# First load whole, x in two transfers of four blocks, both B tiles split ahead of x (hybrid SSD, attention and pooling trunk on 8 cores)

## The chip, the cores and the metric

The kernel runs on the 8 cores of one Trainium2 chip. Each core computes 64 of the 512 tokens and reads for that a window of all earlier tokens; the cores exchange nothing. The metric is the device time in microseconds of the slowest core. The same program runs on every core, so each core streams all of the weights from HBM.

## The reference, cut to what matters

One layer of a streaming encoder. With x of 512 tokens by 1024 features, all in float32:

```
h    = rmsnorm(x, norm1_w)
proj = h @ w_in            # columns: gates 3*1024 | z 1024 | xBC 1024+256+256 | dt 16 | q 512 | k 128 | v 128 | pool 512
y_ssd  = mamba2_ssd(z, conv4(xBC), dt)      # needs xs and B of all earlier tokens
y_att  = sliding_window_attention(q, k, v)
y_pool = causal_pooling(u)
merged = sum over branches of sigmoid(gate) * (y @ w_up)
x = x + merged @ w_out
x = x + square(relu(rmsnorm(x) @ w_mlp_in)) @ w_mlp_out
return rmsnorm(x, final_norm_w)
```

The first product that a core computes is the one for B: the 256 columns "b" of w_in (two tiles of 128 features) against the normalised window of 512 tokens.

## The kernel before, in words

Weights come as a stream of loads of 1 MB (128 partitions by 2048 floats, a row of 8 KB for each partition), issued by SyncE in the order of `STREAM` into eleven ring buffers and later six more (`ring`, `more`). Before SyncE issues a load into a buffer it waits until the load that lay there has been used: until the low half of a split was made (`lo_ready`), or until TensorE has gone past its matmuls (`light_used`, `split_used`). So SyncE runs ahead of TensorE by as many loads as there are buffers.

x comes feature-major, `x_raw[p, k, t]`: eight blocks k of 128 features by 512 tokens, 2 KB for each partition and block. In HBM a partition's eight blocks lie one behind the other.

Products that need all tokens are computed in float32 from two parts. ScalarE copies a half load, called a unit, to `w_parts[..., 0, ...]` in a rounded type (`hi(unit)`, L903), VectorE subtracts that from the original (`lo(unit)`, L1115). There are three buffers for split units (`SPLITS = 3`). Of x, ScalarE makes the high part `xh` (L942) and the squares (L938), VectorE the low part `xl` (L1162) and the running sum of squares (L1154 to L1158). TensorE then does three matmuls for one tile and one block: hi with xh, hi with xl, lo with xh (L505 to L507 in `feature_k`).

The first load holds the two B tiles, each with its eight blocks of 128 by 128. SyncE brings it in two transfers (`load_b`, L408). The first holds blocks 0 to 3 of both tiles, the second blocks 4 to 7, in rows of 2 KB, two for each partition. So unit 0 is the first four blocks of both tiles, and unit 1 the last four. x comes in six transfers of 1, 1, 2, 2, 1 and 1 blocks (`X_PARTS`, L385). On SyncE's queue the order is: B blocks 0 to 3, x0, x1, x2 to 3, B blocks 4 to 7, x4 to 5, x6, x7, and then the loads of the stream (L402).

The three compute engines then walk over k. ScalarE does `hi(0)`, and for each k `xh` and the squares of the block before, with `hi(1)` behind k = 3. VectorE does `lo(0)`, and for each k `xl` and the sum, with `lo(1)` behind k = 3. TensorE first does 34 matmuls of ones (L537) and then, for each k, six matmuls, three for each of the tiles. Behind that come the sums of squares over partitions (L551, L553), dt (L560), and the rest of the layer. GpSimd waits for all transfers of x ahead of `x_own` (L440) and issues small DMAs of constants.

Behind the projections TensorE goes through the gates and branches, the state and the output projection, and then through the MLP (L484 for up, L850 for down), which reads 32 MB of weights. The last two loads come in four pieces each (L422).

Of the kernel before, what the change touches and what calls it, by code (L numbers as in the profile page):

```python
# [25 lines left out]
P = 128  # L26
# [38 lines left out]


N_CONST = 6
X_PARTS = [(0, 1), (1, 2), (2, 4), (4, 6), (6, 7), (7, 8)]

GATE_OF = {("att", 0): 0, ("att", 1): 1, ("pool", 0): 2, ("pool", 1): 3, ("ssd", 0): 4, ("ssd", 1): 5}  # L70

# [130 lines left out]
def build(nc, xw, xtok, wstream, wdt, vecs, grps, rows, nfrow, relb, onehot, poolw, eye, later, upto, tokmask, kmask, rcnt,  # L202
          out):
    with ExitStack() as ctx:
# [118 lines left out]
        def sem(name):  # L323
            return ctx.enter_context(nc.semaphore(name))

        def sems(*names):
            return [sem(n) for n in names]
# [4 lines left out]
        acc_free = sems("acc_free0", "acc_free1")  # L332

        x_loaded = [sem(f"x_loaded{n}") for n in range(len(X_PARTS))]
        first_loaded, window_half_used = sems("first_loaded", "window_half_used")
        vec_loaded, wdt_loaded, eye_loaded, const_loaded, rel_loaded, x_kept, bias_loaded, last_loaded, pool_loaded = sems(
            "vec_loaded", "wdt_loaded", "eye_loaded", "const_loaded", "rel_loaded", "x_kept", "bias_loaded", "last_loaded", "pool_loaded")

# [42 lines left out]
        @block.sync  # L381
        def _(sp):
            def load_x(n):
                part = slice(*X_PARTS[n])
                sp.dma_start(x_raw[:, part, :], xw[:, part, :]).then_inc(x_loaded[n], 16)  # L385

            def load_w(n):
                freed = FREED[n]
                if freed == AFTER_XS5:
                    sp.wait_ge(split_used, UNIT_OF["xs", 5] + 1)  # L390
                elif freed == AFTER_ATT:
                    sp.wait_ge(att_o, 1)
                elif freed == AFTER_HALF:
                    sp.wait_ge(window_half_used, 1)
                elif freed == AFTER_ALL:
                    sp.wait_ge(split_used, len(UNITS))
                elif freed in SPLIT_LOADS:
                    sp.wait_ge(lo_ready, max(i for i, u in enumerate(UNITS) if u[0] == freed) + 1)
                elif freed is not None:
                    sp.wait_ge(light_used, light_count(freed))  # L400
                if n < LOADS - 2:
                    sp.dma_start(slot(n), wstream[n]).then_inc(w_loaded[SLOT[n]], 16)  # L402


            def load_b(part, loaded):

                tiles_of = lambda a: a.rearrange("p (b k) -> p b k", b=B_TILES)
                sp.dma_start(tiles_of(ring[:, 0, part * D:(part + 1) * D]), tiles_of(wstream[0])[:, :, part * D // 2:(part + 1) * D // 2])\  # L408
                    .then_inc(loaded, 16)

            load_b(0, first_loaded)
            for n in range(3):
                load_x(n)
            load_b(1, w_loaded[0])
            for n in range(3, len(X_PARTS)):
                load_x(n)
            for n in STREAM[1:]:
                load_w(n)
            for block in range(4):
                part = slice(block * PANEL, (block + 1) * PANEL)  # L420
                for n in (LOADS - 2, LOADS - 1):
                    sp.dma_start(slot(n)[:, part], wstream[n, :, part]).then_inc(last_loads[block], 16)  # L422
            for c in range(2):
                sp.wait_ge(out_ready[0], 1)
                sp.wait_ge(out_ready[1], 1)
                sp.dma_start(out[:, c * PANEL:(c + 1) * PANEL], x3_n[c * OWN:(c + 1) * OWN, :]).then_inc(out_stored, 16)
            sp.wait_ge(out_stored, 32)
# [32 lines left out]
        def _(pe):  # L460
# [76 lines left out]
                pe.matmul(ps[:, DT_BANK, 0:P], ones[:], ones[:], start=True, stop=True)  # L537


            for k in range(KT):  # L540
                pe.wait_ge(xl_ready, k + 1)
                pe.wait_ge(lo_ready, U_B + k // 4 + 1)
                for b in range(B_TILES):
                    column = (4 * b + k % 4) * P
                    mm = feature_k(U_B + k // 4, b, k, column)
                if k % 4 == 3:
                    mm.then_inc(split_used, 1)

            pe.wait_ge(sum_ready, 1)
            for column, first in [(c, c * P) for c in range(TOK_TILES)] + [(R_MID0, T - BAND)]:  # L550
# [340 lines left out]
        def _(act):  # L891
            own = Order(act, act_own)

            def hi(unit):

                load, half = UNITS[unit]
                if unit == 0:
                    act.wait_ge(first_loaded, 16)
                else:
                    act.wait_ge(w_loaded[SLOT[load]], times_loaded(load))  # L900
                if unit >= SPLITS:
                    act.wait_ge(split_used, unit - SPLITS + 1)
                nc.scalar.copy(w_parts[:, unit % SPLITS, 0, :], slot(load)[:, half * D:(half + 1) * D]).then_inc(hi_ready, 1)  # L903
# [26 lines left out]
            act.wait_ge(set_ready, 1)  # L930
            nc.scalar.activation(std[:, R_ANY:R_ANY + 1], eps[:], ACT.Sqrt)
            hi(0)
            act.wait_ge(vec_loaded, 16)

            def square(k):
# [4 lines left out]
            for k in range(KT):  # L940
# [2 lines left out]
                    .then_inc(xh_ready, 1)  # L943
                if k >= 1:
                    square(k - 1)
                if k == 3:
                    hi(1)
            square(KT - 1)
            hi(2)
            hi(3)  # L950
# [157 lines left out]
        def _(dve):  # L1108
# [38 lines left out]
            dve.wait_ge(wdt_loaded, 16)  # L1147
            dve.tensor_tensor(wdt_n[:, :, 0:HEADS], wdt_raw[:], spread(vec, V_N1, [[1, KT], [0, HEADS]]), ALU.mult).then_inc(wdt_ready, 1)
            lo(0)

            def add_squares(k):
                dve.wait_ge(sq_ready, k + 1)
# [7 lines left out]
            for k in range(KT):  # L1160
# [2 lines left out]
                                         in1=xh[:, k, :].bitcast(F32), op0=ALU.mult, op1=ALU.subtract).then_inc(xl_ready, 1)  # L1163
                if k >= 1:
                    add_squares(k - 1)
                if k == 3:
                    lo(1)
            add_squares(KT - 1)
            lo(2)
            dve.wait_ge(eye_loaded, 16)  # L1170
# [331 lines left out]
```

## Time and profile before

| | us |
|---|---|
| device time, median of 2 runs | 255.37 (255.33 to 255.41) |
| device time of the profiled execution | 255.7 |
| span of its slowest core (6) | 253.9 |
| spans of the eight cores | 248.4 to 253.9 |
| TensorE busy on core 6 | 231.6 (91%) |
| DMA: bytes moved, mean rate | 78.06 MB, 307 GB/s |

The profiled execution took 1.8 us more than the span of its slowest core. The span runs from the first to the last instruction. Times in the rows below are microseconds from the start of the span of the core named.

### The profile page before, as it was taken

Reading aid. Unit: us, or ns where it says so; the run is one execution under the profiler, and the core shown is the slowest. Engines: PE = TensorE matmul, PEld = TensorE weight load, DVE = VectorE, ACT = ScalarE, POOL = GpSimd, SP = SyncE. Lnnn points to the kernel's source line nnn. Section 1 sums busy time; section 2 is a strip of 40 time slices with the busy share of each in tenths; the row PEclk is TensorE's granted clock in tenths of the full one; section 3 lists DMA queues with packets and bytes.
Section 4 is the critical chain, followed back from the end, with each engine's and each line's share of the span. In section 5 each row is a group of like instructions: output and inputs, shape, how many; then the busy total and the mean of one; then the engine's idle time right before and its main releaser. Section 6 shows DMA issues by size and latency. Waiting matters only on the chain.

```text
span 253.9 us, 3087 instructions; the slowest of 8 cores (248.4 to 253.9 us)
## 1 busy us (share of the span) xinstructions
PE 231.6 (91%) x1234; PEld 131.1 (52%) x1234; DVE 102.4 (40%) x179; ACT 74.6 (29%) x129; POOL 12.8 (5%) x27
## 2 busy tenths in 40 slices
PE   7899999999999999999999999999999856556990
PEld 7877587884664867457834445663333212112320
DVE  0399757797876057651544274211110100010003
ACT  2488374734185254221121433003000000000002
POOL 5006230000000000000000000000000000000000
PEclk9999999999999999999999999999999999999798
DMA  6999999999999999999999999999999999999801
GB/s 97 257 360 304 318 277 262 381 306 323 339 342 342 338 339 343 336 341 329 338 346 317 323 318 352 330 343 336 312 341 346 333 338 346 336 333 338 263 31 41
DMA packets 13566, 78.06 MB, mean 307 GB/s; under 512 B 2000, under 2 KB 2128, under 8 KB 4848
## 3 DMA queue, kind: packets, MB, share of 16 engines
q1 hardware_dynamic: 12512, 76.81, 90.7%
q0 software_dynamic: 752, 0.93, 2.9%
q8 instruction: 10, 0.16, 0.3%
q10 hardware_dynamic: 288, 0.11, 0.2%
q14 instruction: 4, 0.03, 0.0%
HBM read 77.20 MB, written 0.26 MB: 305 GB/s over the span
## 4 chain that ended last, share of the span: by engine, by line
PE 75%; DMA 19%; DVE 2%; ACT 1%; SPq 1%; issue 0%; DVEq 0%
PE ps L484 26%; DMA ring<-wstream 15%; PE ps L850 7%; PE ps L505 7%; PE ps L507 6%; PE ps L506 6%; DMA x_raw<-xw 4%; PE ps L699 3%; PE ps L471 2%; PE ps L472 2%; PE ps L473 2%; PE ps L588 1%; PE ps L688 1%; PE ps L836 1%; DVE xl L1162 1%; PE ps L560 1%
## 5 line engine op out<-in xcount | busy, mean ns | idle before, releaser
L505 PE MATMUL ps<-xh,w_parts 128*128 128x512 f32 x80 | 32.3, 403 | 1.3 <-DVE xl L1162 1.3
L850 PE MATMUL ps<-ring,hid_t 128*64 128x512 f32 x88 | 26.8, 626 | 7.1 <-DMA ring<-wstream 4.8
L507 PE MATMUL ps<-xh,w_parts 128*128 128x512 f32 x80 | 31.2, 391 | 0.0
L506 PE MATMUL ps<-xl,w_parts 128*128 128x512 f32 x80 | 31.2, 390 | 0.0
L484 PE MATMUL ps<-ring,h_t 128*64 128x512 f32 x88 | 25.2, 595 | 5.0 <-DMA more<-wstream 3.1
L484 PE MATMUL ps<-ring,xn 128*64 128x512 f32 x120 | 29.1, 597 | 0.0
L1115 DVE TENSOR_TENSOR w_parts<-ring,w_parts 128x1024 fp32r<-128x1024 f32 x18 | 21.9, 1223 | 11.2 <-ACT w_parts L903 11.1
L1127 DVE SCALAR_TENSOR_TENSOR cacc<-pre,vec,cacc 128x512 f32<-128x512 f32 x30 | 22.4, 751 | 7.2 <-ACT cacc L914 6.5
L903 ACT CAST w_parts<-ring 128x1024 fp32r<-128x1024 f32 x18 | 18.7, 1043 | 17.7 <-DMA ring<-wstream 14.5
L1382 DVE TENSOR_SCALAR hid_tok<-ps 128x512 f32<-128x512 f32 x4 | 2.8, 692 | 46.6 <-PE ps L484 46.6
L1096 ACT ACTIVATE hid_t<-ps 128x512 f32<-128x512 f32 x4 | 2.4, 597 | 62.4 <-PE ps L836 62.4
L505 PEld LDWEIGHTS ps<-xh,w_parts 128*128 128x128 f32 x80 | 15.0, 188 | 7.0 <-DVE xl L1162 2.7
L850 PEld LDWEIGHTS ps<-ring,hid_t 128*64 128x64 f32 x88 | 7.6, 141 | 20.7 <-issue 20.7
L484 PEld LDWEIGHTS ps<-ring,xn 128*64 128x64 f32 x120 | 8.6, 137 | 16.0 <-issue 15.9
L507 PEld LDWEIGHTS ps<-xh,w_parts 128*128 128x128 f32 x80 | 15.0, 188 | 3.3
L506 PEld LDWEIGHTS ps<-xl,w_parts 128*128 128x128 f32 x80 | 15.0, 188 | 2.8
L484 PEld LDWEIGHTS ps<-ring,h_t 128*64 128x64 f32 x88 | 7.8, 137 | 16.2 <-issue 16.2
L850 PE MATMUL ps<-more,hid_t 128*64 128x512 f32 x40 | 14.5, 595 | 1.1 <-DMA more<-wstream 1.1
L1121 DVE TENSOR_TENSOR pre<-ps,rinv 128x512 f32<-128x512 f32 x10 | 6.8, 688 | 20.5 <-PE ps L507 19.2
L484 PE MATMUL ps<-more,h_t 128*64 128x512 f32 x40 | 14.7, 595 | 0.0
L914 ACT ACTIVATE cacc<-pre,vec 128x512 f32<-128x512 f32 x10 | 8.0, 811 | 13.9 <-DVE pre L1121 13.9
L537 PE MATMUL ps<-ones 128*128 128x128 f32 x68 | 10.3, 328 | 1.4 <-DVE pre L1144 1.4
(254 smaller groups left out, 300.7 us busy)
## 6 DMA issues: line engine op xcount, KB each, us to landing
ring<-wstream SPq DMA_DIRECT2D x54, 1024.0 KB, 24.9
more<-wstream SPq DMA_DIRECT2D x14, 1024.0 KB, 21.8
ring<-wstream SPq DMA_DIRECT2D x2, 512.0 KB, 9.5
x_raw<-xw SPq DMA_DIRECT2D x4, 256.0 KB, 10.0
x_raw<-xw SPq DMA_DIRECT2D x2, 512.0 KB, 11.0
ring<-wstream SPq DMA_DIRECT2D x4, 256.0 KB, 18.7
more<-wstream SPq DMA_DIRECT2D x4, 256.0 KB, 22.1
bias<-relv_sb POOLq DMA_DIRECT2D x8, 48.0 KB, 9.1
```

What stands on the lines that cost most here:

```text
L484: mm = pe.matmul(ps[c * OWN:(c + 1) * OWN, bank, 0:width], x_of(k), slot(load)[:, at:at + width], start=(k == first), stop=(k == last))
L505: pe.matmul(ps[:, acc % 2, :], hi, xh[:, k, :], start=(k == 0), stop=False)
L506: pe.matmul(ps[:, acc % 2, :], hi, xl[:, k, :], start=False, stop=False)
L507: return pe.matmul(ps[:, acc % 2, :], lo, xh[:, k, :], start=False, stop=(k == KT - 1))
L537: pe.matmul(ps[:, DT_BANK, 0:P], ones[:], ones[:], start=True, stop=True)
L699: pe.matmul(ps[:, 4 + g, :], btok[0:rows_n, n % 2, :], xwd[0:rows_n, n % 2, :], start=(c == 0), stop=(c == TOK_TILES - 1)).then_inc(state_ ...
L850: mm = pe.matmul(ps[c * OWN:(c + 1) * OWN, MLP_BANK, :], hid_t[:, n // 2 % 2, block, own_side], slot(load)[:, block * PANEL:(block + 1) * ...
L903: nc.scalar.copy(w_parts[:, unit % SPLITS, 0, :], slot(load)[:, half * D:(half + 1) * D]).then_inc(hi_ready, 1)
L914: nc.scalar.activation(cacc[:, n % 2, :], pre[:, n % 2, HALO:], ACT.Identity, bias=vec[:, V_CB + tile:V_CB + tile + 1], scale=vec[:, V_CW ...
L1115: dve.tensor_tensor(w_parts[:, unit % SPLITS, 1, :], slot(load)[:, half * D:(half + 1) * D], w_parts[:, unit % SPLITS, 0, :].bitcast(F32), ...
L1121: dve.tensor_tensor(pre[:, n % 2, HALO:], ps[:, acc % 2, :], rinv[:], ALU.mult).then_inc(acc_free[acc % 2], 1)
L1127: ins = dve.scalar_tensor_tensor(out=cacc[:, n % 2, :], in0=pre[:, n % 2, tap:tap + T], scalar=vec[:, V_CW + TAPS * tile + tap:V_CW + TAPS ...
```

## The change

The first load comes as one transfer in its own layout, a row of 8 KB for each partition, and counts on `w_loaded[0]` as every other load. x comes in two transfers of four blocks each, in rows of 8 KB. With the whole layout unit 0 is all of B tile 0 and unit 1 all of tile 1. TensorE therefore waits for both split units ahead of the first block, and gives both buffers back at the last block. ScalarE makes `hi(1)` behind `hi(0)`, VectorE `lo(1)` behind `lo(0)`, both ahead of x. The matmuls, their number and their order over k and tile stay as they were.

```
-X_PARTS = [(0, 1), (1, 2), (2, 4), (4, 6), (6, 7), (7, 8)]
+X_PARTS = [(0, 4), (4, 8)]
...
-        first_loaded, window_half_used = sems("first_loaded", "window_half_used")
+        window_half_used = sem("window_half_used")
...
-            def load_b(part, loaded):
-
-                tiles_of = lambda a: a.rearrange("p (b k) -> p b k", b=B_TILES)
-                sp.dma_start(tiles_of(ring[:, 0, part * D:(part + 1) * D]), tiles_of(wstream[0])[:, :, part * D // 2:(part + 1) * D // 2])\
-                    .then_inc(loaded, 16)
-
-            load_b(0, first_loaded)
-            for n in range(3):
-                load_x(n)
-            load_b(1, w_loaded[0])
-            for n in range(3, len(X_PARTS)):
+            sp.dma_start(ring[:, 0, :], wstream[0]).then_inc(w_loaded[0], 16)
+            for n in range(len(X_PARTS)):
                 load_x(n)
...
+            pe.wait_ge(lo_ready, U_B + B_TILES)
             for k in range(KT):
                 pe.wait_ge(xl_ready, k + 1)
-                pe.wait_ge(lo_ready, U_B + k // 4 + 1)
                 for b in range(B_TILES):
-                    column = (4 * b + k % 4) * P
-                    mm = feature_k(U_B + k // 4, b, k, column)
-                if k % 4 == 3:
-                    mm.then_inc(split_used, 1)
+                    mm = feature_k(U_B + b, b, k, k * P)
+                    if k == KT - 1:
+                        mm.then_inc(split_used, 1)
...
-                if unit == 0:
-                    act.wait_ge(first_loaded, 16)
-                else:
-                    act.wait_ge(w_loaded[SLOT[load]], times_loaded(load))
+                act.wait_ge(w_loaded[SLOT[load]], times_loaded(load))
...
             hi(0)
+            hi(1)
             act.wait_ge(vec_loaded, 16)
...
-                if k == 3:
-                    hi(1)
...
             lo(0)
+            lo(1)
...
-                if k == 3:
-                    lo(1)
```

## Rows read from the trace of the kernel before

**Rows 1.** Spans and mean granted clock of cores.
```profile
core 3: 250.6 us, clock 0.987
...
core 6: 253.9 us, clock 0.990
```

**Rows 2.** The page's slices of 6.35 us: DMA rate.
```profile
GB/s 97 257 360 304 318 277 262 381 306 323 339 342 342 338 339 343 336 341 329 338 346 317 323 318 352 330 343 336 312 341 346 333 338 346 336 333 338 263 31 41
```

**Rows 3.** What TensorE waited for, 26 to 200 us, then 200 to 249 us.
```profile
PE ps L699 <- DVE xwd L1305: 0.2, 1, 0.2
...
PE ps L850 <- DMA ring<-wstream: 4.8, 2, 2.7
PE ps L850 <- DMA more<-wstream: 3.4, 2, 2.3
PE ps L484 <- DMA more<-wstream: 3.1, 1, 3.1
PE ps L484 <- DMA ring<-wstream: 1.9, 1, 1.9
```

**Rows 4.** The chain that ended last, a matmul and from 197 us: start, length, what.
```profile
19.28 0.23 PE ps L506
...
197.42 36.98 DMA ring<-wstream
...
238.55 8.88 PE ps L850 x40
```

**Rows 5.** Stretches of core 6: engines' busy time, PEclk, DMA share, GB/s.
```profile
2.00:4.00 2.00, 2.00 (x11) 2.00 (x11) 0.00 (x0) 1.12 (x2) 2.00 (x5) 1.00 0.94 109
...
8.00:10.00 2.00, 2.00 (x21) 2.00 (x20) 0.77 (x2) 1.04 (x1) 0.00 (x0) 1.00 0.94 168
10.00:12.00 2.00, 1.70 (x16) 1.51 (x14) 0.83 (x2) 0.90 (x2) 0.00 (x0) 1.00 1.01 384
...
156.00:236.00 80.00, 66.76 (x378) 27.26 (x376) 7.31 (x16) 4.77 (x9) 0.00 (x0) 1.00 1.00 337
```

**Rows 6.** Second B transfer, issued at 3.06 us: its size, issue to landing.
```profile
ring<-wstream SPq DMA_DIRECT2D x1, 512.0 KB, 11.4
```

**Rows 7.** Timeline: first xh, first matmul, hi(1), lo(1), x_own, L551, reciprocal.
```profile
11.04 1.51 ACT L942 ACTIVATE xh<-x_raw,vec 128x512 fp32r<-128x512 f32 x2 [1.67 <-DMA x_raw<-xw]
...
12.60 0.50 PE L505 MATMUL ps<-xh,w_parts 128*128 128x512 f32 x1 [0.90 <-DVE xl L1162]
...
15.51 1.04 ACT L903 CAST w_parts<-ring 128x1024 fp32r<-128x1024 f32 x1
...
16.82 1.22 DVE L1115 TENSOR_TENSOR w_parts<-ring,w_parts 128x1024 fp32r<-128x1024 f32 x1
...
18.66 1.15 POOL L440 COPY x_own<-x_raw 128x512 f32<-128x512 f32 x1 [14.30 <-DMA x_raw<-xw]
...
24.67 1.17 PE L551 MATMUL ps<-ones,msum 128*128 128x1 f32 x10
...
26.81 0.19 DVE L1175 RECIPROCAL rtok<-std 128x6 f32<-128x6 f32 x1
```

**Rows 8.** VectorE's two steps per block: durations in ns, min, median, max.
```profile
L1162 DVE SCALAR_TENSOR_TENSOR xl<-x_raw,vec,xh x8: 750/752/980, 11.8 to 22.4; 128x512 fp32r<-128x512 f32 x8
...
L1156 DVE TENSOR_TENSOR msum<-msum,sq x6: 680/684/686, 14.7 to 23.0; 128x512 f32<-128x512 f32 x6
```

**Rows 9.** DMA queue of SyncE, 0 to 151.1 us: moved, and the whole loads issued.
```profile
q1 hardware_dynamic: 7360, 46.56, 93.0%
...
ring<-wstream SPq DMA_DIRECT2D x37, 1024.0 KB, 23.8
more<-wstream SPq DMA_DIRECT2D x6, 1024.0 KB, 18.5
```

**Rows 10.** The same of core 3, 0 to 152.8 us: moved.
```profile
q1 hardware_dynamic: 7452, 47.23, 93.3%
```

**Rows 11.** A stretch of the MLP on core 6, columns as in rows 5.
```profile
235.30:238.70 3.40, 3.40 (x12) 1.24 (x10) 0.00 (x0) 0.11 (x1) 0.00 (x0) 0.50 0.93 296
```

## The prediction

> **What bounds the kernel now.** I read four views, in this order. First the slices of the page. From the fourth on, the DMA rate is near 330 GB/s nearly to the end, with some slices lower near the start [rows 2]. The stretch from 156 to 236 us gives 337 GB/s at a DMA share of 1.00 [rows 5]. Second, who waits for whom on TensorE: from 26 to 200 us it waits 0.2 us in all. From 200 us on it waits 4.8 + 3.4 + 3.1 + 1.9 = 13.2 us, all of it for weights [rows 3]. Third, the chain that ended last: it leaves TensorE at 197.4 us, follows the stream of weights for 37.0 us, and comes back to TensorE at 234.4 us [rows 4]. So TensorE catches up with the stream at about 200 us, and the stream sets the end. Fourth, the first 20 us. There the stream is slow: in four stretches of 2 us from 2 to 10 us the first has 109 GB/s and the last 168, with a mean of 145, and from 10 us on it is 384 [rows 5].
>
> From this follow two rules for the sum. A stream that is g earlier moves the end by g. A TensorE that is e later at B is absorbed by the 13.2 us of waiting, but only as long as the stream keeps running. The stream needs free buffers, and TensorE frees them. So I look for the place where SyncE's lead is smallest. Up to 151.1 us SyncE had issued 43 whole loads [rows 9] and the 3.15 MB of B and x: 43 times 1.0486 MB and 3.15 MB are 48.24 MB. Its queue had moved 46.56 MB. So 1.68 MB were under way, 5.0 us at 337 GB/s, when the next buffer came free. On core 3 the same count is 48.24 less 47.23 MB, 1.01 MB or 3.0 us [rows 10]. From an issue to its first bytes I estimate 1.5 us, since the first transfer is issued at 0.74 us and the stretch from 2 us on moves bytes. Core 6 thus absorbs 5.0 less 1.5, 3.5 us, of e and g together. Beyond this every further microsecond of TensorE's lateness holds the stream up. Core 3 absorbs 1.5 us, but it ends 3.3 us ahead of core 6 [rows 1].
>
> **The change part by part.**
>
> *When x0 to x3 land.* TensorE's start needs 2.1 MB now (the whole first load and four blocks of x). Before it needed the first 0.79 MB, and its first `xh` ran at 11.04 us [rows 7]. Before, the first 2.1 MB ended with the second B transfer, and that landed at 3.06 + 11.4 = 14.5 us [rows 6]. This is the end of the range where rows of 8 KB run no faster than rows of 2 KB. The other end is the steady rate from the start: 2.1 MB at 337 GB/s are 6.2 us, from 2.2 us on, and I add 2 us by which landings trail: by 12 us 4 times 0.29 and 0.77 MB had been moved, so 2.1 MB at 12.4, and they had landed at 14.5. That gives 10.4 us. A start later than 14.5 us has no row that asks for it, since nothing is added to the queue ahead. For the choice: the slow stretch is the one in which rows of 2 KB flow. But the stretch from 10 us on runs at 384 GB/s with rows of 2 and 4 KB, more than the 337 of the 8 KB rows [rows 5]. So short rows alone don't make it slow, and I credit half. I take 13.3 us.
>
> The Trainium skill (DMA: Bandwidth & Descriptors, section Specifications) puts the smallest transfer for line rate at 512 B. By this a row of 2 KB is at full rate already, and longer rows gain nothing. The 384 GB/s agree with it, the 145 before don't refute it, as they may have another cause. What follows from it is rival C.
>
> *The stream.* If half of the rate comes back over the 8 us from 2 to 10 us, the mean goes from some 145 GB/s to some 190, which is 0.36 MB or g = 1.1 us. The ends are 0 (the same rate) and 337 less 145 GB/s over 8 us, 1.5 MB or 4.6 us. I take 1.0.
>
> *The product for B.* With both tiles split ahead, nothing stands between the blocks. VectorE sets the pace, 0.75 for `xl` and 0.68 for the sum [rows 8], with handing over 1.46 us for a block; TensorE needs 6 matmuls of 0.23 [rows 4], 1.39. From the landing: 0.72 for `xh`, 0.1 to hand over, 7 times 1.46, 0.75 for the last `xl`, 1.39 for its matmuls: 13.2 us to L551. Before it was 24.67 less 11.04, 13.6 us, with `hi(1)` (1.04) and `lo(1)` (1.22) in the middle [rows 7]. So L551 comes at 13.3 + 13.2 = 26.5 us, 1.8 late; at the ends, 23.6 (1.1 early) and 27.7 (3.0 late). x4 to x7 are needed 5.8 us behind x0, at 19.1 us. Before, all of x had landed by 18.66 [rows 7], so there is no second wait.
>
> *TensorE's clock.* The matmuls of ones end at about 11.7 us. The first product comes 1.6 us behind the landing, so TensorE is idle for 0.5 to 4.4 us, at my value for 3.2, where it was 0.9 before [rows 7]. In the MLP, after idle times of 2 to 3 us, the granted clock fell to 0.50, the lower of its two levels (1.2 GHz), for 3.4 us [rows 3, 11]. If this happens here, six matmuls take 2.8 instead of 1.39 us for that time, and TensorE falls 1.7 us behind. I take 0.9, half. So e = 1.8 + 0.9 = 2.7 us.
>
> *The splits ahead of x.* B lands whole at 1.05 MB, some 3 us ahead of x0 to x3. `hi(0)`, `hi(1)`, `lo(1)` take 1.04 + 1.04 + 1.22 = 3.3 us. At worst `xl(0)` waits 0.4 us for `lo(1)`. I take nothing, as the ones hide it; if the transfers land closer together it costs up to 1 us of e. Behind `lo(1)` on VectorE stands `xl(0)`, behind `hi(1)` on ScalarE `xh(0)`.
>
> *Later buffers.* Both are given back at the end of the product, not one at k = 3. `hi(3)` waits for that, then `lo(3)` on VectorE: 1.04 + 1.22 = 2.3 us behind the end of B. The reciprocal behind it on VectorE came 2.1 us behind L551 before [rows 7]. So it costs 0.2 us of VectorE, which TensorE doesn't see as it has dt and its other small products to do. If that cover were gone, it would cost 0.2 us.
>
> *SyncE and GpSimd.* Three transfers in place of eight are issued sooner, and with them the loads behind. They queue behind x on the same rings, so nothing overtakes and the cost is 0. GpSimd's copy waits for all of x as before, and its six constants go out behind it, long before they are needed.
>
> **The sum.** On core 6 the end moves by -g or by e - 3.5, whichever is later: -1.0 or 2.7 - 3.5 = -0.8. So -0.8 us. Core 3 moves by e - 1.5 = +1.2 to 251.8 us and stays below. The spans vary among cores by more than this, and a slowest core that gains leaves another as the slowest, so I take -0.5: 255.7 - 0.5 = 255.2 us by the profiled execution, which stood 0.3 above the median of 255.37. My forecast is 255.2 us. A measurement of this kernel can tell some 2%, 5.1 us, from no change; this is no change by that bound.
>
> **The rivals.**
>
> A, faster: the long rows bring nearly the whole rate. The slow stretch holds just the rows of 2 KB, which speaks for it; the 384 GB/s speak against it. Then g = 3.0, landing at 11.2 us, e = -0.3, and the end moves by -3.0 less the unevenness of the cores, -2.7: 252.9 us. At the very end, g = 4.6, it is 251.
>
> B, slower: SyncE runs dry at 151 us. TensorE starts late (landing at 14.5, e = 3.0), the clock falls in full (+1.7) and the split stands in the way (+0.8). Then e is 5.5, and the stream, with no gain, is held up on core 6 by 5.5 - 3.5 = 2.0 us, and on core 3 by 4.0 to 254.6 us. The time is 257.7 us. It decides from e over 3.5 us on. For it speaks that TensorE from 26 to 200 us has no slack, so that the lateness arrives at 151 us in full; against it, that it needs three bad values at once. If a load then comes late for the state's buffers too, 260.
>
> C, the change doesn't do what it says: the rate of the first 10 us hangs on something else, and rows of 8 KB run at 150 GB/s too. g = 0, landing at 14.5, e = 3.0 + 0.9 = 3.9, so the end moves by +0.4: 256.1 us.
>
> **How the numbers follow.** The forecast 0.40, A 0.25, B 0.15, C 0.20. The range leaves out half of A's far side and the far end of B: 252.5 to 258.0 us. Of the chances by 2% (below 250.3, above 260.5), faster gets 0.03, the far end of A; slower 0.04, the far end of B; the rest, 0.93, is no change.
>
> **What would show it.** The landing of the first x transfer, by the first `xh` (13.3; A 11.2, C 14.5). The rate from 2 to 10 us (190 GB/s; A over 270, C 145). The start of L551 (27.4 with the clock). The granted clock at the first product. The bytes under way ahead of the issue near 151 us (1.68 MB before, about 0.5 now), and the rate from 140 to 160 us: below 300 GB/s it is B. TensorE's waits for weights from 200 us on, 13.2 us before, should shrink by about 3 us with no change at the end. The forecast is wrong if the stream isn't what ends last, or if the order of landings isn't that of issues.

## The result, and the profile after

The changed kernel took 258.49 us (median of 11 executions, 256.86 to 260.47) against 255.67 us for the kernel before beside it (median of 10, 255.23 to 256.43). The ratio is 1.0114, with a 95% interval of [1.0075, 1.0152]: 1.1% slower. This is within the 2% bound, but the interval excludes no change. The forecast was 255.2 us with a range of 252.5 to 258.0, so the time lies outside the range, and the sign is wrong. Comparisons leave out executions in which one die ran at a lower clock than the other, which leaves three of experiment 7, whose profile is read on cores 0 to 3, and two of experiment 9, too few for an interval.

The profiled execution took 260.34 us. Its slowest core is again core 6, and answers to [rows 1]:

```profile
core 4: 250.7 us, clock 0.982
...
core 6: 258.6 us, clock 0.968
```

**The page's slices** of 6.46 us, DMA rate, as [rows 2]:

```profile
GB/s 156 287 320 297 346 326 273 266 386 297 327 333 326 338 324 345 336 219 266 336 308 319 318 335 304 305 335 341 330 342 342 340 331 332 343 340 338 215 114 41
```

The first two slices rose from 97 and 257 to 156 and 287. In the middle, slices 18 and 19 (110 to 123 us) have 219 and 266, where the kernel before has 341 and 329. So the loss becomes visible there, some 90 us behind the place that was changed.

**The first 26 us on core 6**, in stretches (columns as [rows 5]):

```profile
2.00:4.00 2.00, 2.00 (x11) 2.00 (x11) 0.00 (x0) 1.15 (x2) 2.00 (x5) 1.00 0.94 237
4.00:6.00 2.00, 2.00 (x12) 2.00 (x10) 0.00 (x0) 0.00 (x0) 0.35 (x1) 1.00 1.03 235
6.00:8.00 2.00, 2.00 (x18) 2.00 (x18) 0.00 (x0) 0.00 (x0) 0.00 (x0) 1.00 0.84 228
8.00:10.00 2.00, 2.00 (x20) 2.00 (x20) 0.00 (x0) 1.93 (x2) 0.00 (x0) 1.00 0.96 284
...
18.00:22.00 4.00, 4.00 (x10) 3.14 (x11) 3.89 (x7) 4.00 (x8) 3.40 (x7) 0.50 1.00 350
22.00:26.00 4.00, 4.00 (x16) 3.25 (x15) 3.93 (x6) 2.53 (x4) 0.00 (x0) 0.83 1.01 259
```

From 2 to 10 us the mean is 246 GB/s (before 145). Core 6 is one of the four cores that were slowest there before (cores 0, 3, 4 and 6 had 145 to 157, the others 226 to 242); over all eight the mean went from 192 to 257. But from 16.6 us on, 1.3 us ahead of the product, the granted clock is 0.50 for 6.8 us.

**The timeline of the same time** (start, length, what, idle time before and its releaser; answers to [rows 7]):

```profile
8.07 1.99 ACT L890 CAST w_parts<-ring 128x1024 fp32r<-128x1024 f32 x2 [4.90 <-DMA ring<-wstream]
14.31 1.33 ACT L930 ACTIVATE xh<-x_raw,vec 128x512 fp32r<-128x512 f32 x2 [4.25 <-DMA x_raw<-xw]
14.53 0.29 DVE L1134 TENSOR_TENSOR wdt_n<-wdt_raw,vec 128x128 f32<-128x128 f32 x1 [13.23 <-DMA wdt_raw<-wdt]
14.74 2.35 DVE L1101 TENSOR_TENSOR w_parts<-ring,w_parts 128x1024 fp32r<-128x1024 f32 x2
...
17.01 1.76 DVE L1149 SCALAR_TENSOR_TENSOR xl<-x_raw,vec,xh 128x512 fp32r<-128x512 f32 x2
...
17.90 0.77 PE L496 MATMUL ps<-xh,w_parts 128*128 128x512 f32 x1 [6.33 <-DVE xl L1149]
...
31.47 1.17 PE L541 MATMUL ps<-ones,msum 128*128 128x1 f32 x10
```

ScalarE had both high parts of B by 10.06 us. VectorE could have made both low parts from then on, but did nothing until 14.53 us. Ahead of `lo(0)` in its program stands the multiplication of the dt weights by the norm vector (L1134, the same line is ahead of `lo(0)` in the kernel before), and it waited 13.2 us for `wdt`, a transfer of 64 KB on ScalarE's queue. That transfer landed 13.2 us after its issue, where it took 6.6 before. Only then came the two low parts, 2.35 us, and only then the first `xl`. So the low parts were not ahead of x at all. The end of the product, L541, is at 31.47 us, 6.8 us later than L551 before; over the eight cores the mean went from 24.0 to 29.8.

**The middle of the run.** First, what SyncE issued from 95 to 125 us, after and then before:

```profile
101.95 0.33 SPq L402 DMA_DIRECT2D ring<-wstream  x1
111.15 0.33 SPq L402 DMA_DIRECT2D more<-wstream  x1
111.53 9.95 SPq L402 DMA_DIRECT2D ring<-wstream  x5
```

```profile
95.14 0.33 SPq L402 DMA_DIRECT2D ring<-wstream  x1
104.34 0.33 SPq L402 DMA_DIRECT2D more<-wstream  x1
104.71 10.03 SPq L402 DMA_DIRECT2D ring<-wstream  x5
```

In both kernels SyncE waits some 9 us for TensorE here and then issues six loads. The whole pattern is 6.8 us later: the lateness of L541 arrived undiminished. Now the queue up to that issue, after (0 to 111.1 us) and before (0 to 104.3 us): packets, MB moved.

```profile
q1 hardware_dynamic: 4570, 33.29, 89.6%
```

```profile
q1 hardware_dynamic: 5230, 31.06, 89.9%
```

In both kernels 33.55 MB had been issued by then (after, as 32 transfers of 1.0486 MB). After, 33.29 MB had moved, so 0.26 MB were left under way; before, 31.06, so 2.49 MB. The stream ran dry. The stretches of core 6 show it:

```profile
100.00:108.00 8.00, 8.00 (x37) 6.21 (x36) 5.50 (x6) 4.22 (x6) 0.00 (x0) 1.00 1.00 337
108.00:112.00 4.00, 4.00 (x20) 2.63 (x20) 2.78 (x8) 0.95 (x2) 0.00 (x0) 1.00 0.66 260
112.00:116.00 4.00, 4.00 (x26) 2.05 (x23) 2.98 (x7) 0.81 (x1) 0.00 (x0) 1.00 0.68 242
116.00:120.00 4.00, 4.00 (x24) 1.66 (x22) 2.39 (x5) 0.95 (x3) 0.00 (x0) 1.00 0.97 242
```

The DMA share (last column but one) falls to 0.66, while TensorE stays busy throughout. The kernel before has 332, 344 and 346 GB/s in the last three stretches, with a share of 0.99 to 1.04. The missing bytes, (72 + 102 + 104) GB/s times 4 us, are 1.1 MB or 3.3 us of stream.

**TensorE's waits from 200 us on** (as [rows 3]):

```profile
PE ps L840 <- DMA ring<-wstream: 3.1, 1, 3.1
PE ps L475 <- DMA more<-wstream: 2.8, 1, 2.8
PE ps L840 <- DMA more<-wstream: 1.8, 3, 0.8
...
PE ps L475 <- DMA ring<-wstream: 1.3, 1, 1.3
```

They shrank from 13.2 to 9.0 us, by 4.2, while TensorE came 6.8 us later. From its matmuls at 193.5 us (before 186.7) to its end it was also busy for 49.4 us in place of 47.5, with a granted clock of 0.83 from 220 to 230 us (before 1.00). That makes 6.8 - 4.2 + 1.9 = 4.5 us, and the span of core 6 grew by 4.7. The bytes give the same from the stream's side. SyncE's queue up to 190 us, after and then before:

```profile
q1 hardware_dynamic: 7939, 57.85, 91.7%
```

```profile
q1 hardware_dynamic: 9141, 59.53, 94.2%
```

The stream is 1.68 MB behind, 5.0 us at 337 GB/s. It was 0.04 MB ahead at 108 us, 0.64 behind at 116 and 1.21 at 124, lost some more in a second dip (0.63 MB under way at 131.6 us, then 250 GB/s from 132 to 136) and near 160 us, and stays 1.6 to 1.8 MB behind from 165 to 235 us. So the whole loss of core 6 is the stream's, and it is complete by 165 us. The chain that ended last starts at the 64 KB transfer of `wdt` and reaches the end over the last piece of the stream:

```profile
1.18 13.23 DMA wdt_raw<-wdt
...
234.14 16.73 DMA more<-wstream
250.91 1.13 PE ps L840 x4
```

### The profile page after: what moved, and what is told of

It reads as the page before. It is cut to its first block, busy times and chain, and to the rows that moved or that the text cites. A ratio compares the mean times of both kernels' runs of the same rounds, so it can differ in the third digit from the quotient of the medians.

```text
span 258.6 us, 3073 instructions; the slowest of 8 cores (250.7 to 258.6 us)
## 1 busy us (share of the span) xinstructions
PE 235.3 (91%) x1234; PEld 133.3 (52%) x1234; DVE 102.2 (40%) x179; ACT 74.2 (29%) x129; POOL 12.4 (5%) x27
## 4 chain that ended last, share of the span: by engine, by line
PE 76%; DMA 12%; SPq 8%; DVE 2%; ACT 1%; issue 1%; ACTq 0%; DVEq 0%
PE ps L475 27%; SPq L413 8%; PE ps L496 8%; PE ps L498 7%; PE ps L497 7%; DMA more<-wstream 6%; DMA wdt_raw<-wdt 5%; PE ps L840 5%; PE ps L689 3%; PE ps L462 2%; PE ps L464 2%; PE ps L463 2%; PE ps L578 1%; PE ps L678 1%; DVE w_parts L1101 1%; PE ps L550 1%
## 5 line engine op out<-in xcount | busy, mean ns | idle before, releaser
L496 PE MATMUL ps<-xh,w_parts 128*128 128x512 f32 x80 | 33.1, 414 | 6.3 <-DVE xl L1149 6.3
L498 PE MATMUL ps<-xh,w_parts 128*128 128x512 f32 x80 | 32.2, 402 | 0.0
L497 PE MATMUL ps<-xl,w_parts 128*128 128x512 f32 x80 | 32.1, 402 | 0.0
L840 PE MATMUL ps<-ring,hid_t 128*64 128x512 f32 x88 | 27.4, 626 | 5.1 <-DMA ring<-wstream 3.1
L475 PE MATMUL ps<-ring,h_t 128*64 128x512 f32 x88 | 26.9, 616 | 4.1 <-DMA more<-wstream 2.8
L496 PEld LDWEIGHTS ps<-xh,w_parts 128*128 128x128 f32 x80 | 15.7, 196 | 11.2 <-DVE w_parts L1101 6.5
L498 PEld LDWEIGHTS ps<-xh,w_parts 128*128 128x128 f32 x80 | 15.6, 195 | 3.4
L497 PEld LDWEIGHTS ps<-xl,w_parts 128*128 128x128 f32 x80 | 15.7, 197 | 3.1
L475 PEld LDWEIGHTS ps<-ring,xn 128*64 128x64 f32 x120 | 8.6, 137 | 16.0 <-issue 15.9
L475 PE MATMUL ps<-more,h_t 128*64 128x512 f32 x40 | 16.4, 641 | 0.0
L1107 DVE TENSOR_TENSOR pre<-ps,rinv 128x512 f32<-128x512 f32 x10 | 6.8, 688 | 23.6 <-PE ps L498 22.0
L840 PE MATMUL ps<-more,hid_t 128*64 128x512 f32 x40 | 15.1, 597 | 0.0
## 6 DMA issues: line engine op xcount, KB each, us to landing
more<-wstream SPq DMA_DIRECT2D x14, 1024.0 KB, 14.5
x_raw<-xw SPq DMA_DIRECT2D x2, 1024.0 KB, 14.4
```

The lines of the kernel that those rows point to most:

```text
L475: mm = pe.matmul(ps[c * OWN:(c + 1) * OWN, bank, 0:width], x_of(k), slot(load)[:, at:at + width], start=(k == first), stop=(k == last))
L496: pe.matmul(ps[:, acc % 2, :], hi, xh[:, k, :], start=(k == 0), stop=False)
L497: pe.matmul(ps[:, acc % 2, :], hi, xl[:, k, :], start=False, stop=False)
L498: return pe.matmul(ps[:, acc % 2, :], lo, xh[:, k, :], start=False, stop=(k == KT - 1))
L840: mm = pe.matmul(ps[c * OWN:(c + 1) * OWN, MLP_BANK, :], hid_t[:, n // 2 % 2, block, own_side], slot(load)[:, block * PANEL:(block + 1) * ...
```

## The experiments

Theory 1: the transfers themselves gained, but TensorE is late at B, so it gives buffers back late, and the stream runs dry near 110 us. Theory 2, the rival: the long rows or their order cost the stream itself, and TensorE's lateness is harmless, as it waits for weights at the end anyway. The chips differ (the kernel before took 255.47 us on the one of the first four experiments, 252.01 and 251.7 on the two others, called the second and the third below), so each is read against the kernel before of its own chip.

**1. TensorE late, transfers untouched: the kernel before with 74 matmuls of ones.**

```
-            for _ in range(34):
+            for _ in range(74):
```

> The kernel before, its transfers and their order untouched, with 74 instead of 34 matmuls of ones ahead of the first product. 40 more at 0.22 us each keep TensorE busy until about 20.3 us, so its product for B starts about 7.7 us late, at full clock, and being no longer paced by VectorE it ends about 6.8 us late (L551 at 31 to 32 us instead of 24.7), as in the changed kernel. Theory 1 (lateness: buffers are given back late, the stream runs dry): the stream has a dip near 105 to 120 us, under 270 GB/s, and the time is 2 to 4 us over the kernel before. Theory 2 (the new transfers themselves cost the stream time, TensorE's lateness is absorbed by its 13 us of waits): the time stays within 0.7 us of the kernel before, with no dip.

Measured: 263.69 us, ratio 1.0331 [1.0301, 1.0361], 8.2 us slower. L551 came at a mean of 31.45 us. Core 6, stretches:

```profile
108.00:112.00 4.00, 4.00 (x20) 2.89 (x19) 2.30 (x3) 1.93 (x4) 0.00 (x0) 1.00 1.00 324
112.00:116.00 4.00, 4.00 (x19) 3.31 (x18) 3.01 (x4) 1.19 (x3) 0.00 (x0) 1.00 0.53 201
116.00:120.00 4.00, 4.00 (x19) 1.65 (x20) 3.33 (x10) 0.32 (x2) 0.00 (x0) 1.00 0.34 92
```

The same gap, deeper, without one transfer changed. Lateness alone makes such a loss. The size is a miss, twice the upper end of what was expected, and it is not clean: on this chip the granted clock averages 0.94 to 0.96, with spells at 0.81 (core 6, 74 to 78 us), so TensorE falls further behind on the way. From L551 on core 6 to the issue that follows the long wait it is 84.6 us here (32.6 to 117.2), where the first profile has 79.7 (24.7 to 104.3). No profile of the kernel before was taken on this chip.

**2. Only B whole: the changed kernel with the six x transfers of before. 3. Only x in two: the kernel before with two transfers of x, B still in halves.**

```
-X_PARTS = [(0, 4), (4, 8)]
+X_PARTS = [(0, 1), (1, 2), (2, 4), (4, 6), (6, 7), (7, 8)]
```

> The changed kernel with x in its six transfers of before, so only B comes whole, with both tiles split ahead of x. Theory 1: x0 lands at 0.26 MB behind B's 1.05 MB, near 10 us, but VectorE must still have wdt and then make both low halves (2.4 us) ahead of the first xl; L541 about 2 us late, at 26.5 us, the time within 0.8 us of the kernel before. Theory 2, with B's whole transfer as the cost: the time is 1.5 to 3 us over before.

```
-X_PARTS = [(0, 1), (1, 2), (2, 4), (4, 6), (6, 7), (7, 8)]
+X_PARTS = [(0, 4), (4, 8)]
...
             load_b(0, first_loaded)
-            for n in range(3):
-                load_x(n)
+            load_x(0)
             load_b(1, w_loaded[0])
-            for n in range(3, len(X_PARTS)):
+            for n in range(1, len(X_PARTS)):
```

> The kernel before with x in two transfers of four blocks and B still in two (order: B blocks 0 to 3, x0 to 3, B blocks 4 to 7, x4 to 7). The first product needs 1.57 MB. Theory 1: x lands near 12 to 13 us, L551 1 to 3 us late, the time within 1 us of the kernel before. Theory 2, with x in two transfers as the cost: 1.5 to 3 us over before.

Measured, second and then third: 258.27 us, ratio 1.0109 [1.0071, 1.0147], and 258.22 us, ratio 1.0144 [1.0093, 1.0196]. Both times are a miss for theory 1, which had expected them within 0.8 and 1 us of the kernel before, and lie where theory 2 had them. The changed kernel itself wasn't run on this chip. In the third L551 came at 24.2 to 26.9 us; in the second L541 spread from 23.1 to 29.4. As this chip's clock is lower in all of them, and differently so from core to core, their times can't say which part costs what. Their starts can. Core 6, second and then third experiment:

```profile
2.00:4.00 2.00, 2.00 (x11) 2.00 (x11) 0.00 (x0) 1.16 (x2) 2.00 (x5) 1.00 0.85 293
...
6.00:8.00 2.00, 2.00 (x14) 2.00 (x14) 0.00 (x0) 1.28 (x2) 0.00 (x0) 1.00 0.82 152
```

```profile
2.00:4.00 2.00, 2.00 (x11) 2.00 (x11) 0.00 (x0) 1.12 (x2) 2.00 (x5) 1.00 0.96 129
...
6.00:8.00 2.00, 2.00 (x18) 2.00 (x18) 0.00 (x1) 0.00 (x0) 0.00 (x0) 1.00 0.99 264
```

On this core the rate is high while rows of 8 KB flow, B in the second and x in the third, and low with rows of 2 KB. From 2 to 4 us the mean over the eight cores is 236 GB/s with B whole and 153 with B in rows of 2 KB (239 and 154 in the changed kernel and the one before). And `wdt` lands late, 7.4 to 11.1 us after its issue, with B whole, but at 5.1 to 6.7 us with x in two and B in halves: what delays it is the whole first load.

**4. The wait for `wdt` out of the way, and 58 matmuls of ones against the clock's fall.** Nothing of the computation is left out; the multiplication is made behind k = 5.

```
-            for _ in range(34):
+            for _ in range(58):
...
-            dve.wait_ge(wdt_loaded, 16)
-            dve.tensor_tensor(wdt_n[:, :, 0:HEADS], wdt_raw[:], spread(vec, V_N1, [[1, KT], [0, HEADS]]), ALU.mult).then_inc(wdt_ready, 1)
             lo(0)
             lo(1)
...
                 if k >= 1:
                     add_squares(k - 1)
+                if k == 5:
+                    dve.wait_ge(wdt_loaded, 16)
+                    dve.tensor_tensor(wdt_n[:, :, 0:HEADS], wdt_raw[:], spread(vec, V_N1, [[1, KT], [0, HEADS]]), ALU.mult).then_inc(wdt_ready, 1)
```

> The changed kernel with two of the three parts of TensorE's lateness taken away: the multiplication of wdt on VectorE, which waited for wdt to 14.5 us and held up both low halves, stands behind k = 5, and 58 instead of 34 matmuls of ones keep TensorE busy until the first product. Theory 1: first product at about 16.0 instead of 17.9 us and at full clock, L541 at about 27.7 instead of 31.5 us (3.0 late instead of 6.8), and the time falls by 1.5 to 3 us, to within 1 us of the kernel before. Theory 2: the transfers are the same, so the time stays 2 to 3 us over before.

Measured: 259.64 us, ratio 1.0185 [1.0129, 1.0241]. L541 came at 26.7 to 28.2 us, a mean of 27.6, as expected. But the time is over 4 us above the kernel before and not within 1: a miss. The ones of core 4 ended at 16.55 us, some 1.5 us behind the first `xl`, and took back a part of what the moved wait gave, but with L541 at the expected time this doesn't explain the miss. That 3.4 us of lateness cost over 4 us here fits the low clock of this chip; no run on it shows that.

**5 and 6. The kernel before and the changed kernel on a second chip.** No edit.

> The kernel before, unchanged, for a profile on the chip of the runs beside it. On the chip of the first four experiments the mean granted clock was 0.94 to 0.96 with stretches at 0.81, where the first profiles have 0.99. Theory 1: if this chip has such stretches too, SyncE's lead near 110 and 151 us is smaller than the 2.6 and 1.7 MB of the first profile, by about 0.34 MB for each microsecond that the lower clock costs TensorE up to there, and TensorE's waits for weights behind 200 us are shorter than 13 us. Theory 2: the lead and the waits are those of the first profile.

> The changed kernel, unchanged, to stand beside the others on one chip. Theory 1: L541 5 to 7 us late and 3 to 5 us over before, more than the 2.9 us of the first comparison if the granted clock is at 0.81 for a part of the time, since the lower clock has used up a part of the lead. Theory 2: 2 to 3 us over before on any chip.

Measured: 251.37 us in one execution (kernel before there: 252.01, median of 13), and, for the changed one, a ratio of 1.0162 [1.0103, 1.0221], 4.1 us slower (256.12 us). L551 was at a mean of 24.3, L541 at 29.2 us. The clock is 0.98 to 0.99 in the kernel before here, so the loss isn't a matter of the low clock of the chip before. Core 1 of the changed kernel:

```profile
108.00:112.00 4.00, 4.00 (x20) 1.78 (x21) 3.34 (x10) 0.32 (x2) 0.00 (x0) 1.00 0.29 121
```

Counting bytes issued and moved as above, the least lead of the kernel before near 151 us is 0.3 MB (core 0) to 1.3 MB on this chip, where the first profile has 1.1 to 1.8. Cores 0, 1 and 4 of the kernel before already fall short there. Core 0:

```profile
152.00:154.00 2.00, 2.00 (x12) 0.71 (x8) 0.65 (x2) 1.94 (x5) 0.00 (x0) 1.00 0.72 197
```

TensorE's waits for weights behind 195 us are also shorter, 6.3 to 9.7 us over the cores, against 8.8 to 13.2 in the first profile. So this chip has less slack than the first at nearly the same clock, and the changed kernel loses more on it.

**7. The kernel before with 57 matmuls of ones,** on the second chip (`range(34)` to `range(57)`).

> The kernel before with 57 instead of 34 matmuls of ones: the product for B starts about 4 us late at full clock and ends about 3 us late (L551 near 27.7 us); the transfers are those of before. Theory 1: between before and the kernel with 74 matmuls of ones, 1.5 to 4 us over before, by about the same amount as the kernels with new transfers whose L551 comes as late. Theory 2: within 0.7 us of before.

Measured: ratio 1.0059 [1.0017, 1.0101] from three executions (253.23, 253.34, 253.96 us), 1.5 us slower. L551 was 2.5 us late on cores 0 to 3 (27.2 against 24.7). Smaller lateness, smaller loss, again with the transfers untouched.

**8. Only the `wdt` multiplication moved,** in the changed kernel, with the 34 ones kept; the second part of the edit of experiment 4. Third chip, as are 10, 11 and 12.

> The changed kernel with only the multiplication of wdt moved behind k = 5 on VectorE, so that both low halves are made while x is still on its way. Transfers and the number of matmuls of ones are unchanged. The first xl should start about 0.8 us behind the first xh (at about 14 us) instead of 2.7 us behind. The clock is still at its lower level for 3.4 to 6.8 us. Theory 1: L541 comes about 2 us sooner than in the unchanged changed kernel, and with the slope so far (1.5 us for 3 us late, 4.1 us for 4.9 us late) the time falls by 1.5 to 3 us. Theory 2: no change against the changed kernel, within 0.7 us.

**12. The changed kernel on the third chip,** the partner of 8. No edit.

> The changed kernel, unchanged, beside the next three on one chip. Theory 1: L541 about 5 us late, 2.5 to 4.5 us over before. Theory 2: the same time; this run is the measure for the next two.

Measured: 254.19 us, ratio 1.0092 [1.0051, 1.0132], and for the unedited change 256.55 us, ratio 1.0186 [1.0131, 1.0241]. So one instruction in another place is worth 2.4 us, half of the loss. Core 4 of experiment 8, timeline:

```profile
8.01 1.99 ACT L890 CAST w_parts<-ring 128x1024 fp32r<-128x1024 f32 x2 [4.83 <-DMA ring<-wstream]
9.19 2.36 DVE L1101 TENSOR_TENSOR w_parts<-ring,w_parts 128x1024 fp32r<-128x1024 f32 x2 [7.89 <-ACT w_parts L890]
13.81 1.33 ACT L930 ACTIVATE xh<-x_raw,vec 128x512 fp32r<-128x512 f32 x2 [3.81 <-DMA x_raw<-xw]
14.57 1.41 DVE L1147 SCALAR_TENSOR_TENSOR xl<-x_raw,vec,xh 128x512 fp32r<-128x512 f32 x2 [3.01 <-ACT xh L930]
```

Now both low parts are done 2.3 us before x lands, as the prediction had it. L541 has a mean of 26.3 us instead of 28.9. Within one execution the cores order themselves by it. In experiment 12 core 2, with L541 at 26.49, and core 5, with 29.85, show at 108 us:

```profile
108.00:112.00 4.00, 4.00 (x29) 2.45 (x26) 3.05 (x6) 0.86 (x2) 0.00 (x0) 1.00 0.96 397
```

```profile
108.00:112.00 4.00, 4.00 (x19) 1.83 (x19) 3.27 (x10) 0.42 (x2) 0.00 (x0) 1.00 0.16 66
```

All eight cores of that execution, by the start of L541 (us), GB/s from 108 to 112 us, and span (us):

| core | 2 | 6 | 0 | 4 | 3 | 5 | 1 | 7 |
|---|---|---|---|---|---|---|---|---|
| L541 | 26.5 | 27.8 | 28.1 | 28.7 | 29.3 | 29.9 | 29.9 | 30.8 |
| GB/s | 397 | 342 | 299 | 260 | 125 | 66 | 135 | 98 |
| span | 248.1 | 249.7 | 249.4 | 250.2 | 253.3 | 252.4 | 254.7 | 253.1 |

The rate at 108 us falls from where L541 is some 28 us, 4 us behind the 24 of the kernel before, and the spans follow, if not in strict order.

**9. Rows of 4 KB, on the second chip: the kernel before, with the halves of B contiguous in HBM and x in four transfers of two blocks.**

```
-X_PARTS = [(0, 1), (1, 2), (2, 4), (4, 6), (6, 7), (7, 8)]
+X_PARTS = [(0, 2), (2, 4), (4, 6), (6, 8)]
...
+                half = slice(part * D, (part + 1) * D)
+                sp.dma_start(ring[:, 0, half], wstream[0][:, half]).then_inc(loaded, 16)
...
+    loads[0] = loads[0].reshape(P, B_TILES, 2, D // 2).transpose(0, 2, 1, 3).reshape(P, LOAD)
```

> The kernel before with rows of 4 KB: the first load is laid out so that each half (blocks 0 to 3 and 4 to 7 of both tiles) is contiguous for each partition, and x comes in four transfers of two blocks (order: B first half, x0 to 1, x2 to 3, B second half, x4 to 5, x6 to 7). The first product needs 1.05 MB instead of 0.79. If longer rows bring the early rate, 1.7 MB are moved 0.5 to 1 us sooner than before, x0 lands at about the same time as before, and L551 comes within 0.7 us of before. Theory 1: the time is that of before or up to 1 us less. Theory 2, by which any coarser transfer costs: 0.5 to 2 us over before.

Measured: 251.39 and 250.54 us, beside 252.01 before; no interval. L551 came at a mean of 23.6 us. Core 6, the first stretches:

```profile
2.00:4.00 2.00, 2.00 (x11) 2.00 (x11) 0.00 (x0) 1.16 (x2) 2.00 (x5) 1.00 0.91 261
...
8.00:10.00 2.00, 2.00 (x20) 2.00 (x19) 1.51 (x3) 1.85 (x3) 0.00 (x0) 1.00 0.90 299
```

From 2 to 10 us the mean over the eight cores is 247 GB/s, against 199 in the kernel before and 268 in the changed one on the same chip. So rows of 4 KB bring most of the early rate, and TensorE still starts on the first half of B. What they don't need is the whole 2.1 MB ahead of the first product.

**10. Experiment 8 with 52 matmuls of ones** (`range(34)` to `range(52)`).

> As the kernel with wdt moved, and 52 matmuls of ones, which end at about 15.4 us, near the time at which the first xl is ready (58 of them in the earlier run ended at 16.6 us, behind it). The clock stays at its upper level. Theory 1: L541 about 0.5 to 1 us sooner than with wdt moved alone, 2 to 3 us late in all, and 1 to 2 us over before, as the kernel before with 57 matmuls of ones. Theory 2: the time of the changed kernel.

Measured: 253.59 us, ratio 1.0073 [1.0043, 1.0104]. The clock didn't fall at the start on any core; core 4, from 14 us:

```profile
14.00:18.00 4.00, 4.00 (x26) 3.49 (x25) 3.90 (x7) 4.00 (x8) 2.55 (x5) 1.00 1.00 332
```

In experiment 8 the same stretch of core 4 has a clock of 0.62. But L541 stayed at a mean of 26.3 us, where 0.5 to 1 us less was expected: the ones ended at 15 us, a bit late, and the first product came at 14.9 to 15.9 us where it had come at 13.3 to 15.5. The intervals of 8 and 10 overlap, so what the clock is worth at the end isn't shown. What it costs the product for B is. From its first matmul to L541:

| cores | granted clock | us |
|---|---|---|
| all eight of experiment 10 | 1.00 throughout | 11.0 |
| 1, 2, 6 of experiment 8 | 1.00 throughout | 11.0 |
| 0, 3, 4, 5, 7 of experiment 8 | 0.50 for some 3.4 us | 12.4 to 12.6 |
| 0, 4, 5 of the changed kernel, first run | 0.50 for some 3.4 us | 12.4 to 12.6 |
| 1, 2, 3, 6, 7 of the same | 0.50 for some 6.8 us | 13.0 to 13.9 |

A fall of 3.4 us costs 1.4 to 1.6 us, one of 6.8 us costs 2.0 to 2.9.

**11. Rows of 4 KB with the `wdt` multiplication moved** (the edits of 9 and 8 together).

> The kernel with rows of 4 KB (B in two contiguous halves, x in four transfers of two blocks) and the multiplication of wdt moved behind k = 5, since with rows of 4 KB wdt lands at 8.5 to 10.5 us instead of 5 to 8 and holds up the first low half. Theory 1: the first product starts 0.5 to 1 us sooner than without the move, L551 0.5 to 1.5 us sooner than before, and the time is 0.3 to 1.5 us under before, because the stream, which sets the end, is some 0.3 to 0.5 MB ahead at 12 us. Theory 2: coarser transfers cost, 0 to 1.5 us over before.

Measured: 251.05 us, ratio 0.9977 [0.9945, 1.0009], L551 at a mean of 23.6 us, as without the move. It can't be told from the kernel before.

**What follows from all.** Lateness is the mean start of L541 or L551 over the cores read, less that of the kernel before; loss is from the ratio on the same chip. The third chip and the one of experiments 1 to 4 have no profile of the kernel before, so the 24.3 of the second stands in.

| kernel | chip | lateness | loss, us |
|---|---|---|---|
| rows of 4 KB, `wdt` moved (11) | third | -0.7 | -0.6 (not resolved) |
| before, rows of 4 KB (9) | second | -0.7 | -1.0 (no interval) |
| before, x in two (3) | of 1 to 4 | 1.4 | 3.7 |
| changed, x in six (2) | of 1 to 4 | 1.5 | 2.8 |
| changed, `wdt` moved, 52 ones (10) | third | 2.0 | 1.8 |
| changed, `wdt` moved (8) | third | 2.0 | 2.3 |
| before, 57 ones (7) | second | 2.5 | 1.5 |
| changed, `wdt` moved, 58 ones (4) | of 1 to 4 | 3.4 | 4.7 |
| changed (12) | third | 4.6 | 4.7 |
| changed (6) | second | 5.0 | 4.1 |
| changed, first run | its own | 5.8 | 2.9 |
| before, 74 ones (1) | of 1 to 4 | 7.2 | 8.5 |

Theory 1 stands: a lateness of TensorE with untouched transfers loses (1, 7), less lateness of the changed kernel loses less (8), and the dry stretch is on the cores that are late (12). Theory 2 isn't needed: transfers with rows of 4 KB and without lateness (9, 11) show no loss, and with rows of 8 KB a lateness of 2.0 us (10) costs 1.8 us, as 2.5 us cost 1.5 with the transfers untouched (7). Rows of 8 KB without lateness have no run, so a cost of their own of up to about a microsecond can't be excluded. On the chip of the first four, 1, 2 and 4 each lose 1.3 us more than their lateness, 1 with untouched transfers, and 3 loses 2.3 more; why 3 loses more is open. The loss isn't strictly in step with the lateness, as 7 and the first run show. On the chip of the first run 5.8 us of lateness cost 2.9: the kernel before has more lead there than on the second chip (1.1 to 1.8 MB near 151 us against 0.3 to 1.3). What gives it that lead is not known.

## Why the prediction was wrong

*What bounds the kernel*: right. The stream ended last, before and after, and TensorE's waits from 200 us on shrank, to 9.0 us.

*When x0 to x3 land*: forecast 13.3 us, range 10.4 to 14.5; the first `xh` ran at 14.31. One microsecond late, within the range.

*The stream*: forecast 190 GB/s from 2 to 10 us; measured 246 on core 6, between the forecast and A's 270. But the landing didn't follow: 11.2 us for A, 14.3 measured, at C's 14.5. A rate and a landing were taken for one thing. By 12 us SyncE's queue had moved 2.38 MB (1.75 before), more than the 2.1 that were needed, and x0 to x3 landed 2.3 us behind that, with 3.05 MB moved. Of the gain 0.31 MB, 0.9 us, was left by 20 us (4.91 against 4.60 MB), which is the g = 1.0 of the forecast, and by 100 us hardly any (29.66 against 29.61). So the early gain of the stream wasn't kept, and the forecast's -g for the end failed too. The Trainium skill's 512 B for line rate (DMA: Bandwidth & Descriptors, Specifications) would have rows of 2 KB as good as longer ones. From 2 to 4 us, with all eight cores starting, the mean over the cores was 154 and 153 GB/s with 2 KB (before, experiment 3) and 239 and 236 with 8 KB (after, experiment 2), so for this stretch the measurement decides against it. From 10 to 12 us core 6 of the kernel before reached 384 with rows of 2 and 4 KB, which agrees with it.

*The splits ahead of x*: this is the step that failed. The prediction priced `hi(0)`, `hi(1)` and `lo(1)` and said "I take nothing, as the ones hide it", with up to 1 us at worst. It looked at what was moved and not at what stands ahead of it in VectorE's program. The line `dve.wait_ge(wdt_loaded, 16)` stands right above `lo(0)` in both kernels. Before, that transfer landed at 1.18 + 6.6 = 7.8 us and hid; after, at 14.4 us, and the first `xl` came at 17.01 instead of 15.0: 2.0 us. Experiment 8 took the wait away, and half of the loss of the third chip went.

*TensorE's clock*: forecast 0.9 us, at most 1.7. TensorE was idle for 6.3 us ahead of the product, as the two delays above added up, and the clock was 0.50 for 6.8 us, not 3.4. From the first matmul to L541 it took 13.57 us, and 11.0 on the cores on which the clock didn't fall (experiments 8 and 10): the clock's term was 2.6. The forecast has 11.6 for the product and 0.9 for the clock, 12.5, so together 1.1 too little. So e = 2.7 + 1.0 + 2.0 + 1.1 = 6.8 us, which is what was measured.

*The slack*: mis-sized and misplaced. The prediction counted the lead at 151 us, 1.68 MB, and put 3.5 us of slack there. With e = 6.8 the stream ran dry at 111 us already. There 2.49 MB, 7.4 us, had been under way before, and less the 6.8 us about the 0.26 MB are what is left. That wasn't enough, as the loads issued from 111.15 us on took time to flow: the DMA share was 0.19 from 112 to 113 us and 0.98 only from 114 us on, 2.9 us behind the issue, where the prediction reckoned 1.5 to the first bytes. With the later dips core 6 absorbed 1.8 of the 6.8 us, not 3.5. The prediction's own rule, end = e - 3.5, gives 3.3 us for core 6, whose span grew by 4.7, and the median time came out 2.8 later than before. That nearness is luck: the place was another, and on the other chips most of the lateness was passed on. The lead at one place, on two cores, was too little; it must be counted at each long wait of SyncE.

*The rivals*: what happened is B, "SyncE runs dry", which decides from e over 3.5 us on and gives 257.7 us; it had a chance of 0.15. It was held for unlikely because it "needs three bad values at once". They aren't independent: a late landing makes the idle time, and the idle time makes the clock fall.

What stays open: what the clock's fall is worth at the end of the kernel (experiment 10 ended its ones too late to tell), the split of the loss between B whole and x in two (2 and 3 ran on the chip with the lower clock), and whether rows of 4 KB gain anything (9 and 11).

## What to carry to other kernels

When work is moved ahead on an engine, read what stands in front of it in that engine's program and where each wait of those instructions lands, the small transfers of other queues too; a wait that was hidden may be what comes last. A late start of the first engine is absorbed only as far as the buffers reach: count bytes issued less bytes moved at every long wait of the issuing engine, and take the smallest. Idle time that one delay makes can lower the clock for the next step, so such bad values come together and deserve more than the product of their chances. An early gain of the stream isn't a gain at the end if the stream later waits for buffers.

## What the runs showed of the hardware

**A small transfer lands later beside longer rows.** `wdt` is 64 KB in rows of 512 B on ScalarE's queue, issued at 1.18 us. Core 6, size and us to landing, before, with rows of 4 KB (experiment 9), and after:

```profile
wdt_raw<-wdt ACTq DMA_DIRECT2D x1, 64.0 KB, 6.6
```

```profile
wdt_raw<-wdt ACTq DMA_DIRECT2D x1, 64.0 KB, 7.2
```

```profile
wdt_raw<-wdt ACTq DMA_DIRECT2D x1, 64.0 KB, 13.2
vec<-vecs ACTq DMA_DIRECT2D x1, 44.0 KB, 7.5
```

Over the cores it is 4.7 to 7.2, 7.2 to 9.2, and 10.9 to 13.2 us; `vec` went from 2.3 to 7.5 on core 6. Nothing was added to ScalarE's queue. Experiments 2 and 3 tell the two changed transfers apart, both on one chip: with B whole and x in rows of 2 KB `wdt` takes 7.4 to 11.1 us and `vec` 5.9 to 8.1, with B in rows of 2 KB and x in rows of 8 KB behind it 5.1 to 6.7 and 1.9 to 2.5, as before. So it is the long rows at the head of SyncE's queue that matter. The Trainium skill (DMA: Bandwidth & Descriptors, Queues, rings and completion order) has each of the 16 engines go round its queues and drain a whole packet of several descriptors from one before it takes the next; if so, longer rows would make that turn longer. The direction agrees, and so does the size of a packet on SyncE's queue, 2.2 KB before and 7.5 KB after over the first 12 us (1.75 MB in 794 packets, 2.38 MB in 319). That this turn is the cause no run here isolates.

**The clock after an idle start.** Idle for 6.3 us ahead of the product, core 6 was granted 0.50 for 6.8 us; idle for 4.65 us, core 4 of experiment 8 was granted 0.50 for 3.4 us; idle for 0.3 us, cores 5 and 6 of experiment 10 kept 1.00. In experiment 8 the clock fell on the five cores that were idle for 3.2 to 4.7 us and not on the three that were idle for 2.0 to 2.6. The idle time alone doesn't decide: in experiment 3 core 2 fell after 2.1 us, core 1 didn't after 2.9.

**Engines busy, rate low, behind a dry place.** On core 6 of the changed kernel the rate was 242 GB/s from 116 to 120 us at a DMA share of 0.97, with 3.4 MB under way at 116 us. The other seven cores had 252 to 299 GB/s in the same stretch at shares of 0.96 to 1.03, where the kernel before has 346 on core 6. Why is open.
